# A resident slot for the side weights, four page slots, and no meeting ahead of the sequences

## What was changed

The side weights of a layer are loaded once, 2 MB into ring slot 5 (the slot of the input projection's weights), right behind the first two sequences' pages; the pages rotate through the four slots 0 to 3. The meeting ahead of the steps is gone: queries and the first window scores are placed inside and right behind stage_a, and single waits guard what the meeting guarded. Each side product moves to the next step, and the last step does two.

```diff
-HALF_SLOTS = (0, 1, 2, 3, 5)
+HALF_SLOTS = (0, 1, 2, 3)
...
-        side = big[:, 15888:16400]
+        side = ring[IN_SLOT]
...
-            window = [big[:, 6400:11776], big[:, 0:5376]]
+            window = [big[:, 6400:11776], big[:, 1024:6400]]
...
             order += [("pages", l, 2 * b + x, page_slot(b, x), sem["c_rows_mm"], DB * l + b + 1) for b in range(1, DB) for x in range(2)]
+            order.append(("w_side", l, 0, IN_SLOT, sem["side_mm"], DB * l + DB))
...
-            def load_side(l, c):
-
-                if c == 0:
-                    sp.wait_ge(late_outputs, 64 * l + 64)
-                else:
-                    sp.wait_ge(sem["side_mm"], DB * l + c)
-                sp.dma_start(side, w_side[l, c]).then_inc(sem["side_full"], 16)
...
                 load_pages(l, 1, numbers, 1)
-                load_side(l, 0)
+                load("w_side", l, 0, w_side[l])
                 for b in range(2, DB):
                     numbers = page_numbers(b)
                     load_pages(l, b, numbers, 0)
                     load_window(l, b)
-                    load_side(l, b - 1)
                     load_pages(l, b, numbers, 1)
-                load_side(l, DB - 1)
...
             def first_scores(l):
 
                 pe.wait_ge(sem["queries_made"], l + 1)
+                pe.wait_ge(sem["proj_ev"], 32 * l + 23)
                 window_scores(l, 0)
+
+            def first_max(l):
+
+                pe.wait_ge(sem["tail27_ev"], l + 1)
+                pe.wait_ge(sem["mixed"], l + 1)
+                pe.wait_ge(sem["tok_ev"], 5 * l + 5)
                 window_max(l, 0)
...
-                side_products(l, b)
+                if b:
+                    side_products(l, b - 1)
                 pe.wait_ge(sem["c_sums"], n8)
                 mm(PS[:, 5, 133:134], K("later"), Q.t[i2][:, 0:1], start=True, stop=True).then_inc(sem["c_later_mm"], 1)
                 if more:
                     window_scores(l, b + 1)
+                else:
+                    side_products(l, b)
...
                 stage_a(l)
+                first_scores(l)
                 page_tokens(l)
-                meet(pe)
-                first_scores(l)
+                first_max(l)
                 for b in range(DB):
...
                 c(V.tensor_copy(kS[:, 2:4, :], PT[:, CK:CK + 2, SEQ:T]))
+                queries(l)
                 dve.wait_ge(sem["proj_mm"], 32 * l + 24)
...
             def queries(l):
 
-                dve.wait_ge(outputs, l * OUTS + OUTS)
-                dve.wait_ge(sem["states_landed"], l * STATES + STATES)
-                c(V.memset(big[:, 5376:6400], 0.0))
-                for v in seq.v:
-                    V.tensor_copy(v[0:NS, 10, :], vA[0:NS, 2, :])
+                dve.wait_ge(sem["tok_mm"], 5 * l + 2)
+                c(V.memset(big[:, 0:1024], 0.0))
...
+            def own_values(l):
+
+                dve.wait_ge(sem["tok_ev"], 5 * l + 3)
+                dve.wait_ge(sem["states_landed"], l * STATES + STATES)
+                for v in seq.v:
+                    i = V.tensor_copy(v[0:NS, 10, :], vA[0:NS, 2, :])
+                c(i)
+                dve.wait_ge(outputs, l * OUTS + OUTS)
...
-                side_add(l, b)
+                if b:
+                    side_add(l, b - 1)
+                if not more:
+                    side_add(l, b)
...
                 stage_a(l)
-                meet(dve)
-                queries(l)
                 window_max(l, 0)
                 window_bias(l, 0)
+                own_values(l)
                 window_probs(l, 0)
```

More of the change, by code:

```diff
@@ L230, in page_slot @@
             return HALF_SLOTS[(2 * b + x) % len(HALF_SLOTS)]
-        cvo = big[:, 5760:6272]
-        side = big[:, 15888:16400]
+        cvo = big[:, 13228:13740]
+        side = ring[IN_SLOT]
         crowded = sb("crowded", 1, I32)
@@ L296, in trunk @@
             a_max, a_sum, a_scale, c_later = (big[:, 15880 + 2 * i:15882 + 2 * i] for i in range(4))
-            qA, qC = v4(big, 5376, DB, 2, 32), v4(big, 5888, DB, 2, 32)
+            qA, qC = v4(big, 0, DB, 2, 32), v4(big, 512, DB, 2, 32)
             pA, pC = v3(pA_, 0, 3, 128), v3(pC_, 0, 5, 128)
@@ L371, in trunk @@
                   " mixer_squares mixer_norm_mm conv_silu scan_copied rotated mixed "
-                  "decays_spread scan_mm states_landed side_full side_mm side_added "
+                  "decays_spread scan_mm states_landed side_mm side_added "
                   "router_mm gates_turned  gate_parts tails_kept conv_done "
@@ L953, in unit_weigh, with side_products @@
                 i.then_inc(sem["unit_out_mm"], 1)
-            def side_products(l, b):
+            def side_products(l, c):
+                last = c == DB - 1
                 pe.wait_ge(sem["mixed"], l + 1)
-                pe.wait_ge(sem["side_full"], 16 * (DB * l + b + 1))
-                if l or b:
-                    pe.wait_ge(sem["side_added"], DB * l + b)
+                slot, count = fill["w_side", l, 0]
+                if c == 0:
+                    half_full(slot, count)
+                elif c == DB // 2:
+                    full(slot, count)
+                if not last and (l or c):
+                    pe.wait_ge(sem["side_added"], DB * l + c)
+                w, out = side[:, 512 * c:512 * c + 512], PS[:, 0, 0:T] if last else PS[:, 5, 192:512]
                 for x, k in enumerate((2, 3, 6, 7)):
-                    i = mm(PS[:, 5, 192:512], side[:, 128 * x:128 * x + 128], mT[:, k, :], start=(x == 0), stop=(x == 3))
+                    i = mm(out, w[:, 128 * x:128 * x + 128], mT[:, k, :], start=(x == 0), stop=(x == 3))
                 i.then_inc(sem["side_mm"], 1)
@@ L1620, in _ @@
                 keep_page_tokens(l)
-                meet(act)
                 window_exp(l, 0)
@@ L2011, in side_add @@
             def side_add(l, b):
-                tmp, o = rr[:, 0:64].rearrange("p (b i) -> p b i", b=DB), PS[:, 5, 192:512]
+                own_tmp = rr[:, 64 * (b % 2):64 * (b % 2) + 64]
+                tmp, o = own_tmp.rearrange("p (b i) -> p b i", b=DB), PS[:, 0, 0:T] if b == DB - 1 else PS[:, 5, 192:512]
                 dve.wait_ge(sem["side_mm"], DB * l + b + 1)
@@ L2016, in side_add @@
                 c(tt(tmp, o[:, SEQ:T].rearrange("p (b i) -> p b i", b=DB), spread(mods[l][:, 16 + b, 1:9], 2, 8), M_))
-                tt(xT[:, b, SEQ:T], xT[:, b, SEQ:T], rr[:, 0:64], A_).then_inc(sem["side_added"], 1)
+                tt(xT[:, b, SEQ:T], xT[:, b, SEQ:T], own_tmp, A_).then_inc(sem["side_added"], 1)
             def unit_args(l, b):
@@ L2379, in _ @@
                 window_tokens(l)
-                meet(pool)
                 page_tokens(l)
@@ L2459 @@
         "w_out": tiles(a["w_out"], 512)[:, :, :, [0, 1, 4, 5]].transpose(0, 2, 1, 3, 4).reshape(L, 128, 8, 512),
-        "w_side": tiles(a["w_out"], 128)[:, :, :, [2, 3, 6, 7]].reshape(L, 8, 128, 512),
+        "w_side": tiles(a["w_out"], 128)[:, :, :, [2, 3, 6, 7]].reshape(L, 8, 128, 512).transpose(0, 2, 1, 3),
         "w_gate": tiles(a["w_exp_gate"], 512)[:, :, 0], "w_up": tiles(a["w_exp_up"], 512)[:, :, 0],
```

## What the kernel has to compute

```python
o_a, _ = dilated_gather_attn(aq, k_all, v_all, ...)     # A: cached window of each sequence + its own rows
k_all = concat([cache_sb_k[page_table], ck])            # C: 16 pages of 128 cached rows per sequence
o_c = stick_breaking(cq, k_all, v_all, past_len, b_sb)
o_b = gla(...); o_d = ssd(...)                          # B and D need no cached rows
mixed = concat([o_a, o_b, o_c, o_d]) @ w_out
x = x + gate1 * mixed
x = x + gate2 * hier_moe(rmsnorm(x) * (1 + scale2) + shift2)
```

## The kernel as it stood

| what | value |
|---|---|
| time, median of 3 runs | 1803.24 us (1802.55 to 1809.56) |
| the profiled execution, its own time | 1807.14 us |
| its span in the profile | 1805.0 us |
| busy: TensorE, VectorE, ScalarE, GpSimd | 92%, 30%, 21%, 4% of the span |
| moved by DMA | 609.54 MB, 338 GB/s over the span |
| chain that ended last: TensorE, DMA, VectorE | 72%, 16%, 6% |
| one transfer of pages (8 to a slot), of a window, of side weights | 256 KB, 2432 KB, 256 KB |

### One profiled run, no edit

One profiled execution on the slowest core, in us unless ns is written; L12 is line 12 of the kernel. 1 busy time (PEld: TensorE's weight loads), 2 busy tenths in 40 slices (PEclk: granted clock), 3 DMA queues, 4 the chain that ended last, 5 costly groups with the idle time before them and its releaser, 6 DMA issues.

```text
span 1805.0 us, 22202 instructions
## 1 busy us (share of the span) xinstructions
PE 1662.6 (92%) x8968; PEld 805.6 (45%) x8968; DVE 538.0 (30%) x1221; ACT 376.3 (21%) x721; POOL 66.8 (4%) x96
## 2 busy tenths in 40 slices
PE   5999979888999999999889997998899999999985
PEld 1577745554333333333235775555533333333322
DVE  1343467652001001010133545766500010100113
ACT  2221135322101111111022212543211111011101
POOL 2000100010000000000010002000100000000001
PEclk8999889998999999999999999999899999999998
DMA  9942399947999999999976317996669999999993
GB/s 390 403 165 84 131 378 384 385 183 288 414 422 421 421 421 421 422 420 422 406 295 261 140 60 280 393 380 244 256 284 422 421 421 422 421 421 422 421 421 143
DMA packets 113772, 609.54 MB, mean 338 GB/s; under 512 B 13443, under 2 KB 15748, under 8 KB 52482
## 3 DMA queue, kind: packets, MB, share of 16 engines
q1 hardware_dynamic: 110418, 595.77, 82.2%
q0 software_dynamic: 3248, 12.28, 1.9%
HBM read 602.19 MB, written 5.81 MB: 337 GB/s over the span
## 4 chain that ended last, share of the span: by engine, by line
PE 72%; DMA 16%; DVE 6%; issue 2%; ACT 2%; POOL 1%; SPq 0%; POOLq 0%; PEldq 0%; DVEq 0%; PEld 0%; ACTq 0%
PE PS L1163 26%; DMA ring<-in_w_gate 12%; PE PS L675 12%; PE PS L1105 3%; PE PS L1121 3%; DMA ring<-in_w_down 3%; PE PS L633 3%; PE PS L604 2%; PE PS L962 2%; PE PS L1044 2%; PE PS L1142 2%; PE PS L1113 2%; PE PS L641 1%; PE PS L891 1%; PE PS L995 1%
## 5 line engine op out<-in xcount | busy, mean ns | idle before, releaser
L1163 PE MATMUL PS<-ring,big 128*64 128x512 f32 x3072 | 684.5, 597 | 40.5 <-DMA ring<-in_w_gate 21.8
L1163 PEld LDWEIGHTS PS<-ring,big 128*64 128x64 f32 x3072 | 219.9, 137 | 469.3 <-issue 466.6
L1307 ACT ACTIVATE big<-PS 128x512 f32<-128x512 f32 (+7 forms) x244 | 152.8, 648 | 820.9 <-PE PS L1163 357.4
L675 PE MATMUL PS<-mT,ring 128*128 128x320 f32 x768 | 220.2, 442 | 0.0
L1660 DVE TENSOR_TENSOR big<-big,PS 128x320 f32<-128x320 f32 (+3 forms) x92 | 49.9, 548 | 417.1 <-PE PS L1163 362.5
L675 PEld LDWEIGHTS PS<-mT,ring 128*128 128x128 f32 x768 | 145.7, 193 | 60.7 <-issue 6.0
L2317 POOL TENSOR_TENSOR big<-big 128x320 f32<-128x320 f32 x35 | 30.2, 862 | 1328.8 <-ACT big L1303 1327.4
L2182 DVE COPY mT<-PS 128x512 f32<-128x512 f32 x16 | 11.1, 692 | 223.4 <-PE PS L1121 223.4
L604 PE MATMUL PS<-cst,big 128*128 128x128 f32 (+4 forms) x432 | 67.4, 282 | 1.0 <-ACT big L1307 1.0
L604 PEld LDWEIGHTS PS<-cst,big 128*128 128x128 f32 (+4 forms) x432 | 47.0, 140 | 47.5 <-issue 42.2
L1303 ACT ACTIVATE big<-PS 128x512 f32<-128x512 f32 x32 | 19.1, 597 | 228.8 <-PE PS L1163 228.8
(11 more groups left out here) (301 smaller groups left out, 1456.5 us busy)
## 6 DMA issues: line engine op xcount, KB each, us to landing
ring<-in_w_gate SPq DMA_DIRECT2D x128, 1024.0 KB, 20.7
ring<-in_w_up SPq DMA_DIRECT2D x128, 1024.0 KB, 22.4
ring<-in_w_down SPq DMA_DIRECT2D x128, 1024.0 KB, 20.5
ring<-in_pool_kv SPq DMA_DIRECT2D x256, 256.0 KB, 7.2
ring<-in_w_ada SPq DMA_DIRECT2D x48, 1024.0 KB, 14.3
big<-in_windows SPq DMA_DIRECT2D x16, 2432.0 KB, 10.9
ring<-in_w_in SPq DMA_DIRECT2D x24, 1024.0 KB, 5.0
big<-in_w_side SPq DMA_DIRECT2D x16, 256.0 KB, 11.8
```

The source lines that it names most:

```text
L675: i = mm(PS[:, c % 2, 0:T], in_block(j)[:, k, m * 128:(m + 1) * 128], mT[:, k, :], start=(k == 0), stop=(k == 7))
L1163: i = mm(PS[SLOTS * x:SLOTS * x + SLOTS, out_bank + half, :], stationary(k, x), w, start=(k == 0), stop=(k == steps - 1))
L1307: return nc.scalar.activation(out, in_, ACT.Copy)
```

## A guess before measuring

Bound: step work and the full load stream (388 GB/s), close together. Per layer, six 19 us steps take 114 us instead of 104, starting 10 us earlier, about cancelling; 2 us allowed for side waits and clock. Predicted 1799 us, range 1784 to 1812.

## On the chip

Slower: a run takes 4.3% more time than it did.

The changed kernel took 1884.45 us (median of 4 runs, 1880.66 to 1888.97) beside 1802.9 us before. The ratio is 1.0428, 95% interval [1.0392, 1.0464]: slower by 4.3%. The forecast was 1799 us, at most 1812. The profiled execution took 1888.97 us, its span is 1887.2 us, 82.2 us longer than before.

The account below looks back on a forecast made before the run.

Parts of the forecast that it names:

- the steps begin 10 us earlier: Start of each layer's steps: queries made inside stage_a bring the first prompt scores from 242.4 to about 232 us.
- a loop closes through the window: In the steps: page weighing frees slots, eight pages and a window load, window scores follow; about 19 us per step, against 17.4.
- 1.5 us to start: In the step loop: estimated time for the load stream to start, added to 12.2 us for eight pages and a window.
- the slow end of the range: In the steps: a loop of 20 us per step, giving 1812 us.
- The load term: In the step loop: 2.1 + 2.6 MB at 388 GB/s take 12.2 us, plus an estimated 1.5 us to start.
- The compute term: In the step loop: from the start of the window scores to the end of the page weighing, 5.35 us.
- The strongest way to a faster end: In the steps: window load not held back so far, steps keep 17.5 us, nearly 10 us per layer stay, 1784 us.
- The side weights' late arrival: Ahead of one side product in the steps: a 2.35 us wait that the change was to remove.
- the 2 us per layer allowed for it and for the clock: Per layer: a gain of 2 us allowed for the side waits and a warmer TensorE.

## Review

### Why the prediction was wrong

The main cause: with four slots both page slots of a sequence come free only when the step two before it has weighed its pages, and the window's load stood behind eight of those pages in the one in-order queue of loads, though the window's own buffer was free long before. Each window then came late for its scores, which stand ahead of the next page weighing, so every step waited for a load that the step before had let start. In one turn read from the trace the buffer was free 15.7 us before those pages were weighed. The six steps from step 0 to step 6 took 25.0 us each instead of 17.4. Asking for the window ahead of the pages, with all the rest of the change kept, took the ratio from 1.0428 [1.0392, 1.0464] to 0.9976 [0.9947, 1.0004], and TensorE's wait for windows from 76.8 to 2.8 us.

- **That the steps begin 10 us earlier was right.** The prompt scores of the first step (its first attention matmuls for the prompt) ran at 232.2 us instead of 242.4, as forecast. By the end of that step 6 us were left (pages weighed at 248.26 us, against a next page request at 254.25 before): the second window landed at 239.4 us, 1.5 us after TensorE was ready for it, and the page weighing took 3.52 us instead of 1.93.
- **That a loop closes through the window was right; its length was mis-sized.** The prediction summed 12.2 us for the bytes of eight pages and a window, 1.5 us to start and 5.35 us from the window scores to the end of the page weighing to about 19 us per step, and let that meet the early start at no change. It measured 25.0 us, on the mean of six turns 16.6 us to the window scores and 8.4 us from there; the shortest turn took 23.7 us, where the slow end of the range allowed for 20. Six turns at 6 us more are 36 us per layer; the early start that shrank adds some 4; 40 us in the first layer were measured. This is the step that failed.
- **The load term: 13.7 us forecast, 16.6 us measured on the mean.** The 388 GB/s came from a stretch in which the queue was never empty. In the loop the queue runs dry, and the stream starts anew at each end of a step. In one turn (271.9 to 288.5 us) it moved 5.56 MB, 335 GB/s, some 0.84 MB of them already pages behind the window. The 1.5 us to start was an estimate that no row of before showed; the DMA rate of that turn, in 40 slices of 0.415 us, bears it out with four slices, 1.7 us, at 84 GB/s or less. What was missed comes after it, among it a dip to 173 to 183 GB/s in slices in which the pages are still being asked for:

```profile
GB/s 0 0 35 84 266 395 410 183 173 183 306 341 375 331 405 405 395 341 538 595 516 281 508 281 516 328 422 609 281 469 328 516 207 294 309 291 346 385 370 380
```

Holding the pages behind the window back, so that the queue asked for them only once it had landed, did not shorten the term: 16.9 us on the mean of six turns. In one of its turns (296.0 to 311.6 us, 4.85 MB, 310 GB/s), with nothing behind it, the window's own tail moved 194 GB/s and less in the last five slices (2 us), so the pages behind it seem to fill time that would else stay empty:

```profile
GB/s 231 53 31 52 210 399 367 268 273 147 215 247 304 346 315 320 362 357 352 404 653 436 554 349 499 399 449 399 399 499 299 548 299 648 299 194 139 89 13 0
```

- **The compute term: 5.35 us forecast, 8.4 us measured on the mean.** It was taken at full clock and left out the last part of the page weighing (0.56 us). A step that waits 5 to 7 us for its window gives TensorE less to do, and its clock fell: the granted clock was 0.84 over the steps, and 16 window scores took 2.36 us, which answers to the lower of its two levels (1.2 GHz), instead of 1.21 us at 2.4 GHz. In turns where the page weighing was slow as well it took 3.6 us instead of 1.93. Twelve matmuls on constants in the wait brought the clock to 0.98, this term to 6.0 us, the turn from 25.0 to 23.0 us, and the ratio from 1.0428 [1.0392, 1.0464] to 1.0273 [1.0225, 1.0321]: about a third of the loss is this second effect of the wait.
- **The strongest way to a faster end did not come, even with the loop opened.** It supposed nearly 10 us per layer to keep if the load stream alone set the pace. With the windows asked for first the stream did set it, at 386 GB/s and a share of 1.04, and the ratio was 0.9976 [0.9947, 1.0004]. From the request for the first window to stage_out's first matmul the layers took 163.4 and 165.8 us instead of 166.0 and 165.2: about 2 us gained of nearly 20. TensorE started earlier, but the stream did not, and TensorE waited for pages instead. Putting the meeting of the four engines back there changed the ratio by 0.0012, inside the intervals, and these lengths by less than 1 us.
- **The side weights' late arrival did go.** How much that was worth beside the 2 us per layer allowed for it and for the clock is not shown. With four slots it weighs more than with five: with the slots cut on the kernel before, where the side weights still came a step at a time, TensorE waited for them 104.3 us in all (7.1 us in the kernel before with its five slots), and the ratio was 1.0669 [1.0614, 1.0725], worse than the whole change.

What stays open: what share the resident side weights alone have in the run that took the loss back; no run had them without the later side products and the queries inside stage_a. Why the stream dips while pages are being asked for, and why a window's tail is slow, was not taken apart further.

### What to carry to other kernels

When a buffer rotation gets shorter, write down for each load in the in-order queue when its room is free and who is ahead of it: a load whose room is free early must not stand behind one whose room comes free late, or the consumer's next step waits for a load that its last step let start. Size such a loop with the rate of a stream that starts empty and with the clock that the engine has after a wait, not with the rates of the full stretch. And before a start is moved earlier, look at the DMA share of the stage behind it: at 1.04 a start nearly 10 us earlier per layer left about 2 us in two layers.

### What the runs showed of the hardware

- The DMA stream moved 388 GB/s in a stretch in which its queue never ran empty, and 310 to 335 GB/s over the 16 to 18 us from an empty queue to the window's landing, in four such stretches; the queue took 4.0 to 5.0 us to ask for eight pages of 256 KB, 0.5 to 0.6 us each.
- With a wait for loads of 5 to 7 us in each step of 25 us TensorE's granted clock was 0.84 over the steps, and 0.98 with matmuls in that wait; the work behind the wait took up to twice as long (2.36 us instead of 1.21), on the very path that released the next loads.
- Transfers asked for behind a window did not slow it: a median of 10.2 us to land with eight pages behind it, 10.0 us with none.
